# Spreading the weight sums of a decoder block over two stages, and re-ordering the loads at its stage borders

## The chip, the cores and the metric

The kernel runs on the 8 cores of one Trainium2 chip, all with the same program and each on its own half sequence. The time is device microseconds of the slowest core. The runs of the kernel before gave 2135.8, 2138.62 and 2139.0 us.

## What is computed

```python
h = rmsnorm(x, pre_mix_norm)
q_r, k_r, v_r, g_r, q_s, k_s, v_s, gate_r, gate_s = split(h @ w_in)
y_r = (silu(g_r) * groupnorm(retention_chunkwise(q_r, k_r, v_r))) @ w_ret_out
y_s = swa_gqa_sinks(q_s, k_s, v_s) @ w_swa_out
x = x + rmsnorm((sigmoid(gate_r) * y_r + sigmoid(gate_s) * y_s) @ w_out, post_mix_norm)
u = square(relu(rmsnorm(x, pre_mlp_norm) @ w_up))
x = x + rmsnorm(u @ w_down, post_mlp_norm)
```

4 sequences of 8192 rows of 1024, 4 retention heads (128 keys, 256 values), 8 window heads of 64 with 2 key heads, window 128, hidden width 4096. A core has 4096 rows. The core with the second half of a sequence needs the retention state of the first half, and every core runs the code for it.

## The kernel before

There is no planner: each engine's program is written out by hand, and semaphores join them. Five stages follow one another on every engine.

**Prefix** (`pe_prefix`, `act_prefix`, `dve_prefix`, `pool_prefix`, `sp_prefix`). 32 chunks of 128 earlier rows make the state. POOL's queue loads pairs of chunks, cast to bf16, into the ring `xb`; PE transposes a chunk (`tr`), multiplies it with `wk` (`keys`), and adds outer products in groups of four chunks (`outer`). `wk` is `wkf`, the f32 key weights that SP loads first, times a gain. POOL's queue also loads the parts of `winA`, the weights of the next stage; its `pool_prefix` holds the order. SP's queue loads the value weights (`wvf`) and the constants.

**Mixers** (`pe_first` and so on). 32 chunks; each projects, makes retention and window scores, outputs and the new state. In a chunk POOL runs `sink_shift`, `sums(c, 0, 3)`, two issues of the gate weights `wg` (chunks 0 to 7), `group_root`, `sums(c, 3, 5)`, a row norm, `copies`, and `state_copy` of the state for the next chunk. `group_root` gives the factors with which DVE makes `ret` (L908), and PE's `kv` (L701) waits for `ret`, since it writes the banks that `ret` reads. SP's queue transposes the probabilities (`PTs`, L1124) that PE's `win_out` (L691) reads.

**Weight sums.** The up and down products are done in blocks with 7 products for 8 (Strassen-like, after Winograd), and their weights are sums of weight blocks: 32 sections, 16 of `w_up` and 16 of `w_down`. A section is a load of 1 MB f32 (`win`, or `vin` in the merge), five sums and two copies on POOL, and a store of 0.9 MB bf16 (`wu_s` or `wv_s`). Sections 0 to 23 are done in the mixers, one in each of chunks 0 to 23, with one buffer `wout`: the first sum of a section waits for the store of the section before. Sections 24 to 31 (`down_weights`) are done in groups 1 to 8 of the merge.

**Merge** (`pe_second` and so on). 16 groups of 256 rows. PE's order is merge(g,0), out(g-1), merge(g,1), merge(g,2), merge(g,3); a merge makes two gates and two mixes for a quarter of the columns, DVE multiplies them (`t`), and POOL adds them into `mT` (L1366). out(g) (L1224) needs all four `mT` of g, the last from its seventh matmul on. SP loads the transposed rows of the next group, stores `out` and `h_s`, and loads the residual rows.

**Up and down.** 64 steps of 7 products (L1503), which store `u_s` by SP's queue, and 16 groups of 7 products (L1780). The summed weights come back as `wu` (8 parts) and `wv` (7 parts), the activations by `uT`.

Four places where stages meet are touched. Group 0 of the merge is loaded (`sp_group(sp, 0)`) in chunk 30, and `wo` is issued there by POOL's queue. At the end of the merge SP issues `wu` 3 to 7 and then the transpose `hT` of 512 rows. At the end of the up stage SP issues `wv` 1, 2, 3, 7, 6 and the second `uT`.

## Time and profile before

| | |
|---|---|
| median of 3 runs | 2138.62 us (2135.8 to 2139.0) |
| the profiled execution | 2139.91 us, span 2138.2 us on its slowest core |
| the cores' spans | 2113.5 to 2138.2 us |
| granted TensorE clock | 0.978 to 0.983 |
| busy on the slowest core | PE 93%, DVE 54%, POOL 40%, ACT 37% |
| PE idle in all | 148.6 us |

Times in the trace count from the span's start on the slowest core, core 1. The stages there: prefix to 174.3, chunk 0 of the mixers from 191.8, chunk 31 from 774.6, merge to 1304.3, up to 1713.1, down to the end. In a row of the timeline stand start, duration, engine, line, operation, output and inputs, shape, count, and in brackets the idle time of that engine before it and what ended it. "SPq" is a DMA's issue by SP.

### The profile page before, as it was taken

The numbers are of one execution on the slowest core, as the hardware profiler recorded it, in microseconds if no ns is written. First come the engines' busy times: TensorE is split into PE (matmuls) and PEld (weight loads), VectorE is DVE, ScalarE is ACT, GpSimd is POOL, SyncE is SP. The second block draws the span as 40 slices with busy tenths as digits, with TensorE's granted clock in tenths as the row PEclk, the third lists the DMA queues.
The fourth block names the chain that finished last, engine by engine and source line by source line (L and its number), as shares of the span: only waits on it lengthen the run. The fifth ranks groups of instructions, "written<-read, shape, count | busy, mean of one in ns | idle before, by whom it ended". The sixth has DMA issues, their size and how long they took to land.

```text
span 2138.2 us, 49640 instructions; the slowest of 8 cores (2113.5 to 2138.2 us)
## 1 busy us (share of the span) xinstructions
PE 1989.6 (93%) x16556; PEld 1382.4 (65%) x16556; DVE 1157.2 (54%) x1963; ACT 791.0 (37%) x1756; POOL 846.5 (40%) x1072
## 2 busy tenths in 40 slices
PE   4889988999999989999999999899999959999997
PEld 2445656666666758767778777788888824444443
DVE  2675555666666643434444435566666635555554
ACT  3453434554445532322323333455555511111111
POOL 2312465665663223535532223455555512111221
PEclk9999999999999999999999999999999989999999
DMA  8976999998997877587666557433333694455541
GB/s 148 176 114 133 221 222 212 229 229 226 227 224 169 149 131 182 172 234 188 170 156 169 139 129 230 150 109 105 105 109 107 214 320 168 167 178 177 179 168 69
DMA packets 372392, 369.04 MB, mean 173 GB/s; under 512 B 247600, under 2 KB 303024, under 8 KB 368176
## 3 DMA queue, kind: packets, MB, share of 16 engines
q1 hardware_dynamic: 355696, 342.27, 58.2%
q0 software_dynamic: 16448, 23.60, 7.7%
q8 instruction: 139, 2.28, 0.5%
q14 instruction: 109, 0.89, 0.2%
HBM read 204.58 MB, written 125.83 MB: 155 GB/s over the span
## 4 chain that ended last, share of the span: by engine, by line
PE 68%; DMA 13%; POOL 7%; SPq 4%; issue 4%; DVE 3%; ACT 0%; DVEq 0%; POOLq 0%; ACTq 0%
PE bank L1503 17%; PE bank L1780 17%; PE bank L1170 15%; PE bank L1224 5%; PE bank L565 5%; POOL wout L1019 5%; DMA wu_s<-wout 3%; PE bank L559 3%; DMA wv_s<-wout 3%; PE bank L385 2%; PE bank L375 2%; DMA uT<-u_s 2%; DMA xb<-xprev 1%; SPq L1419 1%; DMA PTs<-P 1%
## 5 line engine op out<-in xcount | busy, mean ns | idle before, releaser
L1503 PE MATMUL bank<-hb,wu 128*128 128x256 bf16 x2560 | 303.9, 273 | 3.7 <-DVE ud L1630 1.9
L1780 PE MATMUL bank<-wv,uc 128*128 128x512 bf16 x1280 | 284.0, 381 | 18.4 <-ACT junk L1825 15.5
L1503 PEld LDWEIGHTS bank<-hb,wu 128*128 128x128 bf16 x2560 | 250.3, 98 | 37.1 <-issue 7.2
L565 PE MATMUL bank<-winA,xT 128*128 128x512 bf16 (+1 forms) x1288 | 257.1, 356 | 0.0
L1170 PE MATMUL bank<-xTg,wg 128*128 128x256 bf16 x2048 | 236.5, 274 | 1.9 <-DMA xTg<-xs_s 1.9
L1780 PEld LDWEIGHTS bank<-wv,uc 128*128 128x128 bf16 x1280 | 125.6, 98 | 171.7 <-issue 22.7
L1170 PEld LDWEIGHTS bank<-xTg,wg 128*128 128x128 bf16 x2048 | 200.9, 98 | 30.6 <-issue 2.9
L559 PE MATMUL bank<-xT,winA 128*128 128x128 bf16 x3336 | 202.4, 219 | 0.0
L559 PEld LDWEIGHTS bank<-xT,winA 128*128 128x128 bf16 x3336 | 189.1, 98 | 7.4
L565 PEld LDWEIGHTS bank<-winA,xT 128*128 128x128 bf16 x1288 | 116.5, 100 | 115.3 <-issue 14.1
L1689 POOL TENSOR_TENSOR uo<-u 128x512 bf16<-128x512 f32 x128 | 133.6, 1044 | 145.0 <-ACT u L1558 86.3
L1019 POOL TENSOR_TENSOR wout<-win 128x512 bf16<-128x512 f32 x120 | 165.3, 1401 | 23.7 <-DMA wu_s<-wout 16.5
L1366 POOL TENSOR_TENSOR mT<-t,t 128x512 bf16<-128x512 f32 x64 | 81.1, 1266 | 227.5 <-DVE t L1328 227.5
L1503 PE MATMUL bank<-hT,wu 128*128 128x256 bf16 x1024 | 133.5, 274 | 9.2 <-ACT ud L1554 9.2
L1914 POOL TENSOR_TENSOR dss<-dss 128x1 f32<-128x1 f32 x32 | 10.7, 334 | 323.3 <-ACT junk L1825 322.3
L795 ACT ACTIVATE P<-bank,nm 128x256 bf16<-128x256 f32 x256 | 100.3, 475 | 89.5 <-DVE nm L890 89.5
L1170 PE MATMUL bank<-retTg,wro 128*128 128x256 bf16 x1024 | 123.7, 275 | 6.2 <-DMA swaTg<-swa_s 6.1
L1780 PE MATMUL bank<-wv,uT 128*128 128x512 bf16 x512 | 117.0, 382 | 3.2 <-DMA wv<-wv_s 3.2
L1224 PE MATMUL bank<-wo,mT 128*128 128x512 bf16 x512 | 113.3, 379 | 1.1 <-POOL mT L1366 1.1
L1503 PEld LDWEIGHTS bank<-hT,wu 128*128 128x128 bf16 x1024 | 100.4, 98 | 21.3 <-issue 9.4
L1170 PEld LDWEIGHTS bank<-retTg,wro 128*128 128x128 bf16 x1024 | 100.5, 98 | 20.0 <-issue 7.7
L1325 DVE TENSOR_TENSOR t<-bank,sgr 128x512 f32<-128x512 f32 x64 | 44.2, 691 | 127.5 <-PE bank L1170 127.5
(139 smaller groups left out, 3095.4 us busy)
## 6 DMA issues: line engine op xcount, KB each, us to landing
u_s<-uo SPq DMA_DIRECT2D x128, 256.0 KB, 2.3
uT<-u_s SPq DMA_DIRECT2D x16, 2048.0 KB, 8.6
xin<-x SPq DMA_DIRECT2D x32, 512.0 KB, 5.5
win<-w_up SPq DMA_DIRECT2D x64, 256.0 KB, 6.8
xres<-x SPq DMA_DIRECT2D x32, 512.0 KB, 5.2
out<-xres SPq DMA_DIRECT2D x32, 512.0 KB, 3.3
cx<-out SPq DMA_DIRECT2D x16, 1024.0 KB, 5.4
out<-cx SPq DMA_DIRECT2D x32, 512.0 KB, 2.6
```

The costliest lines, as they stand in the source:

```text
L375: ins = pe.matmul(bank[2 + i % 2][:], lhsT=pxT[i % 2][:, k, :], rhs=wk[:, k, :], start=(k == 0), stop=(k == 7))
L559: ins = pe.matmul(bank[b][:, t * 128:(t + 1) * 128], lhsT=lhs(k), rhs=xT[c % 3][:, k, :], start=(k == 0), stop=(k == 7))
L565: ins = pe.matmul(bank[b][:, off:off + n], lhsT=xT[c % 3][:, k, :], rhs=winA[:, k, c0:c0 + n], start=(k == 0), stop=(k == 7))
L795: ins = act.activation(out=P[:, half, g * 2 + r, :], in_=bank[(6 if half == 0 else 4) + g][:, r * 256:(r + 1) * 256], func=AF.Exp, scale=- ...
L1019: pool.tensor_tensor(out=wout[:, p - 1, :], in0=t[:, a, :], in1=t[:, b, :], op=op).then_inc(po_wp, 1)
L1170: ins = pe.matmul(bank[b][:, t * 256:(t + 1) * 256], lhsT=w[:, k, c0 + t * 128:c0 + (t + 1) * 128], rhs=src[:, k, :], start=(k == 0), stop ...
L1224: ins = pe.matmul(bank[4 + 2 * cc + ct][:], lhsT=mT[g % 2][:, dt, cc * 128:(cc + 1) * 128], rhs=wo[:, dt, ct * 512:(ct + 1) * 512], start= ...
L1325: dve.tensor_tensor(out=t1[n % 2][:], in0=bank[2][:], in1=sgr[n % 2][:], op=ALU.mult).then_inc(ve_t1, 1)
L1366: pool.tensor_tensor(out=mT[g % 2][:, 2 * j:2 * j + 2, :].rearrange("p k t -> p (k t)"), in0=t1[n % 2][:], in1=t2[n % 2][:], op=ALU.add).t ...
L1503: ins = pe.matmul(bank[b][:, t * 256:(t + 1) * 256], lhsT=wu[q][:, p - 1, k, t * 128:(t + 1) * 128], rhs=rhs(k), start=(first and t == 0 a ...
L1689: pool.tensor_tensor(out=uo[n % 3][:, k, i, :], in0=src[n % 2][:], in1=src[n % 2][:], op=ALU.mult).then_inc(po_q, 1)
L1780: ins = pe.matmul(bank[b][:], lhsT=lhs(k // 2, k % 2), rhs=wv[p][:, k, :], start=(first and k == 0), stop=(k == 15), skip_group_check=not ...
```

## The change

Sections 0 to 12 are done in the mixers, each over two chunks: an even chunk makes two sums ahead of the group root and two behind it, an odd chunk one ahead and the two copies behind. The gate weights `wg` are issued once a chunk over 16 chunks. Sections 13 to 31 are done in the merge: 13 in group 0, then two a group to group 9, one behind the inverse roots as before and one between merge(g,2) and merge(g,3). In the prefix `xb` has 8 slots for 6; the loads of pairs 1 to 3 wait for the halves of `wkf`; the key columns of `winA` are cast by POOL from `wkf` and not loaded; the other weight loads and SP's constants are placed elsewhere. `sp_group(sp, 0)` moves to chunk 29, the `wo` loads to the start of POOL's merge. ScalarE's queue issues `wu` 3 to 7. `wv` 1, 2 and 3 are issued one step earlier each, as are `wv` 4, 5 and the first `uT`; some buffers lie elsewhere for it.

```diff
-NDF = 8
+NSF = 13
...
         def load(p):
-            if p >= 6:
-                pool.wait_ge(pe_pn, 8 * ((p - 6) // 2 + 1))
+            if p >= 8:
+                pool.wait_ge(pe_pn, 8 * ((p - 8) // 2 + 1))
...
-        for p in range(16):
-            if p >= 3:
-                pool.wait_ge(pe_ptr, 2 * (p - 3) + 1)
+        load(0)
+        pool.wait_ge(ld_wkf[0], 64)
+        load(1)
+        pool.wait_ge(ld_wkf[1], 64)
+        load(2)
+        load(3)
+        for k in range(8):
+            pool.tensor_copy(out=winA[:, k, KR:KR + 512], in_=wkf[:, k, :]).then_inc(po_kr, 1)
...
+        for p in range(4, 16):
+            pool.wait_ge(pe_ptr, 2 * (p - 4) + 1)
             load(p)
-            if p == 3:
+            if p == 5:
                 weights(ld_ksvs, KS, KS + 256)
...
-            if p == 5:
+            if p == 6:
                 weights(ld_qr, QR, QR + 512)
-            if p == 7:
-                weights(ld_kr, KR, KR + 512)
-            if p == 9:
+            if p == 8:
...
-            if p == 13:
+            if p == 14:
                 weights(ld_gr, GR + 512, GR + 1024)
...
         for c in range(NT):
+            s = c // 2
             sink_shift(c)
-            if c < 16 + NDF:
-                sums(c, 0, 3)
-            if c < 8:
...
+            if s < NSF:
+                sums(s, 0, 2) if c % 2 == 0 else sums(s, 4, 5)
+            if c < 16:
+                k, hf = divmod(c, 2)
...
             group_root(c)
-            if c < 16 + NDF:
-                sums(c, 3, 5)
+            if s < NSF:
+                sums(s, 2, 4) if c % 2 == 0 else copies(s)
...
-            if c == NT - 2:
-                pool.wait_ge(pe_g, 2 * NT)
-                pool.wait_ge(pe_kv, 2 * (NT - 1))
-                pool.wait_ge(po_sb, NT)
-                for k in range(8):
-                    pool.dma_start(out=wo[:, k, :], in_=w_o_d[k * 128:(k + 1) * 128, :]).then_inc(ld_wo, 16)
...
+            if c % 2 == 0 and c // 2 + 1 < NSF:
+                sp_part_load(sp, c // 2 + 1, win[(c // 2 + 1) % 2])
+            if c == NT - 3:
...
+            if c % 2 == 1 and c // 2 < NSF:
+                sp_part_store(sp, c // 2, wout)
...
+        act.wait_ge(st_wp, 16 * 32)
+        act.wait_ge(pe_ys, 4 * NG)
+        load_wu(act, 3)
+        load_wu(act, 4)
         out(NG - 1)
+        for q in range(5, 8):
+            load_wu(act, q)
...
+        for k in range(8):
+            pool.dma_start(out=wo[:, k, :], in_=w_o_d[k * 128:(k + 1) * 128, :]).then_inc(ld_wo, 16)
         for g in range(NG):
             merge(g, 0)
             if g >= 1:
                 inv_root(2 * g - 2)
                 inv_root(2 * g - 1)
-            if 1 <= g <= 8:
-                down_weights(NDF + g - 1)
+            if 1 <= g <= 9:
+                sums(NSF + 2 * g - 1)
             merge(g, 1)
             merge(g, 2)
             if g >= 1:
                 pool_x1_root(pool, 2 * g - 2)
+            if g <= 9:
+                sums(NSF + 2 * g)
             merge(g, 3)
...
-        sp.wait_ge(pe_ys, 4 * NG)
-        for q in range(3, 7):
-            sp_wu(sp, q)
-        sp.wait_ge(pe_z, 2 * NT)
-        sp_wu(sp, 7)
+        sp.wait_ge(pe_yr, 4 * NG)
         sp_hT(sp, 1)
...
-            if n == NQ - 2:
+            if n == NQ - 3:
                 sp.wait_ge(pe_m, pe_at[NQ - 4, 6])
                 sp_wv(sp, 1)
-            if n == NQ - 1:
+            if n == NQ - 2:
                 sp.wait_ge(pe_m, pe_at[NQ - 3, 6])
                 sp_wv(sp, 2)
```

What POOL does in one of the mixers' first chunks, before (L1019 are the sums, L1038 the issues of `wg`, L1000 and L1002 the group root, L1024 the copies):

```order
L994 TENSOR_TENSOR es_70<-nm_68,nsink_60 128x8
L1019 TENSOR_TENSOR wout_175<-win_174 128x512 x3
L1038 DMA wg_79<-w_in 128x1024 x2
L1000 TENSOR_TENSOR gss_66<-gss_66,c_ge_59 128x4
L1002 TENSOR_TENSOR gss_66<-gss_66,nhalf_45 128x4
L1019 TENSOR_TENSOR wout_175<-win_174 128x512 x2
L976 TENSOR_SCALAR fss_62<-fss_62 128x1
L978 TENSOR_TENSOR fss_62<-fss_62,nhalf_45 128x1
L1024 CAST wout_175<-win_174 128x512 x2
L988 CAST Sbf_105<-S_92 128x1024
```

And in the changed kernel, an even chunk and the start of the odd one behind it (L1035 are the sums, L1055 the issue of `wg`, L1022 and L1024 the group root, L1040 the copies):

```order
L1016 TENSOR_TENSOR es_69<-nm_67,nsink_60 128x8
L1035 TENSOR_TENSOR wout_177<-win_175 128x512 x2
L1055 DMA wg_79<-w_in 128x1024
L1022 TENSOR_TENSOR gss_65<-gss_65,c_ge_59 128x4
L1024 TENSOR_TENSOR gss_65<-gss_65,nhalf_45 128x4
L1035 TENSOR_TENSOR wout_177<-win_175 128x512 x2
L998 TENSOR_SCALAR fss_61<-fss_61 128x1
L1000 TENSOR_TENSOR fss_61<-fss_61,nhalf_45 128x1
L1010 CAST Sbf_106<-S_92 128x1024
L1016 TENSOR_TENSOR es_70<-nm_68,nsink_60 128x8
L1035 TENSOR_TENSOR wout_177<-win_175 128x512
L1055 DMA wg_79<-w_in 128x1024
```

Ahead of the group root stand two sums and one issue, or one sum and one issue, where three sums and two issues stood.

POOL at the start of the merge, in the changed kernel: groups 0 and 1 (L1382 is the addition into `mT`, before L1366; L1390 to L1395 the inverse roots, L1404 and L1406 a section of the weight sums).

```order
L1409 DMA wo_80<-w_out 128x1024 x8
L1382 TENSOR_TENSOR mT_81<-t_124_167,t_126_169 128x512
L1382 TENSOR_TENSOR mT_81<-t_125_168,t_127_170 128x512
L1382 TENSOR_TENSOR mT_81<-t_124_167,t_126_169 128x512
L1404 TENSOR_TENSOR vout_188<-vin_186 128x512 x5
L1406 CAST vout_188<-vin_186 128x512 x2
L1382 TENSOR_TENSOR mT_81<-t_125_168,t_127_170 128x512
L1382 TENSOR_TENSOR mT_82<-t_124_167,t_126_169 128x512
```

Section 13 now stands between the third and the fourth `mT` of group 0, where nothing stood; the issues of `wo` stood ahead of the last `sink_shift` and `group_root` of the mixers.

ScalarE at the end of the merge, in the changed kernel (L1286 are the squares behind out(15), L1564 the first copy of the up stage):

```order
L1273 ACTIVATE sgs_163<-bank 128x512
L1430 DMA wu_191<-wu_s 128x7168
L1430 DMA wu_192<-wu_s 128x7168
L1286 ACTIVATE junk_46,bss_49<-bank 128x512 x2
L1286 ACTIVATE junk_46,bss_50<-bank 128x512 x2
L1430 DMA wu_193<-wu_s 128x7168
L1430 DMA wu_194<-wu_s 128x7168
L1430 DMA wu_195<-wu_s 128x7168
L1564 COPY ud_196<-bank 128x512
```

These five issues stood in SP's queue ahead of the transpose `hT`.

## Rows read from the trace of the kernel before

**Rows 1.** Windows over chunks 0-7, 8-23, 24-30: stretch, length, engines' busy us, clock, DMA, GB/s.

```profile
191.79:363.20 171.41, 148.35 (x1569) 97.85 (x1568) 93.31 (x208) 72.72 (x202) 97.53 (x122) 0.93 1.02 223
363.20:655.80 292.60, 277.43 (x3137) 190.84 (x3136) 187.42 (x416) 145.06 (x400) 181.45 (x208) 0.99 0.90 221
655.80:774.55 118.75, 118.64 (x1373) 83.47 (x1372) 80.03 (x182) 61.37 (x171) 27.68 (x51) 1.00 0.76 146
```

**Rows 2.** The timeline of chunk 21, which makes a section.

```profile
600.99 0.39 PE L639 MATMUL bank<-qrT,krT 128*128 128x128 bf16 x4
...
607.78 4.62 POOL L1019 TENSOR_TENSOR wout<-win 128x512 bf16<-128x512 f32 x3 [0.77 <-DMA wv_s<-wout]
...
612.36 0.20 POOL L1000 TENSOR_TENSOR gss<-gss,c_ge 128x4 f32<-128x4 f32 x1
...
615.00 0.38 PE L701 MATMUL bank<-v,kdec 128*128 128x256 bf16 x2 [0.82 <-DVE ret L908]
```

**Rows 3.** DMA issues of `wu_s` in chunks 0-7: count, KB, median us to landing.

```profile
wu_s<-wout SPq DMA_DIRECT2D x8, 896.0 KB, 9.2
```

**Rows 4.** The timeline of chunk 26, without a section.

```profile
689.81 0.22 PE L639 MATMUL bank<-qrT,krT 128*128 128x128 bf16 x1
...
698.73 0.20 POOL L1000 TENSOR_TENSOR gss<-gss,c_ge 128x4 f32<-128x4 f32 x1 [3.07 <-ACT junk L813]
...
702.74 0.60 PE L701 MATMUL bank<-v,kdec 128*128 128x256 bf16 x4
```

**Rows 5.** The timeline of PE in the prefix.

```profile
31.58 3.38 PE L375 MATMUL bank<-wk,pxT 128*128 128x512 bf16 x8 [17.70 <-DVE wk L425]
...
113.09 1.01 PE L364 MATMUL bank<-ident,xb 128*128 128x128 bf16 x8 [13.70 <-DMA xb<-xprev]
```

**Rows 6.** Windows in the prefix, columns as in Rows 1.

```profile
0.00:150.00 150.00, 105.61 (x643) 54.73 (x644) 83.05 (x184) 64.38 (x94) 41.19 (x78) 0.95 0.91 156
97.50:113.00 15.50, 1.89 (x9) 0.69 (x7) 4.62 (x9) 0.00 (x0) 0.00 (x0) 0.67 1.07 202
```

**Rows 7.** The timeline of POOL, PE and SP where mixers and merge meet.

```profile
775.38 4.38 POOL L1062 DMA_DIRECT2D wo<-w_out  x8 [0.57 <-POOL Sbf L988]
...
793.65 1.04 PE L691 MATMUL bank<-vs,PTs 128*128 128x65 bf16 x16 [9.22 <-DMA PTs<-P]
794.50 5.96 PE L1170 MATMUL bank<-xTg,wg 128*128 128x256 bf16 x32
...
814.63 0.94 SPq L1442 DMA_DIRECT2D vin<-w_down  x2
...
821.25 7.07 PE L1224 MATMUL bank<-wo,mT 128*128 128x512 bf16 x32
```

**Rows 8.** The issues there: count, KB, median us to landing.

```profile
vin<-w_down SPq DMA_DIRECT2D x2, 1024.0 KB, 7.9
```

**Rows 9.** The timeline of one merge group, POOL, PE and DVE.

```profile
885.90 7.07 PE L1224 MATMUL bank<-wo,mT 128*128 128x512 bf16 x32
...
895.76 6.18 POOL L1391 TENSOR_TENSOR vout<-vin 128x512 bf16<-128x512 f32 x5
...
903.95 1.27 POOL L1366 TENSOR_TENSOR mT<-t,t 128x512 bf16<-128x512 f32 x1
...
908.62 1.28 DVE L1297 SCALAR_TENSOR_TENSOR hrow<-xres,css,gpl 128x1024 bf16<-128x1024 f32 x1 [2.56 <-POOL css L1354]
```

**Rows 10.** The timeline of SP, ACT and PE behind the merge.

```profile
1305.56 29.59 SPq L1419 DMA_TRANSPOSE hT<-h_s  x1
...
1342.39 0.63 ACT L1578 ACTIVATE uo<-u 128x512 bf16<-128x512 f32 x1 [10.59 <-DMA u_s<-uo]
...
1343.64 0.80 PE L1503 MATMUL bank<-hT,wu 128*128 128x256 bf16 x3 [9.19 <-ACT ud L1554]
```

**Rows 11.** The timeline of PE where up and down meet.

```profile
1757.38 5.77 PE L1780 MATMUL bank<-wv,uc 128*128 128x512 bf16 x16 [15.45 <-ACT junk L1825]
```

**Rows 12.** A window ahead of it, columns as in Rows 1.

```profile
1662.00:1675.00 13.00, 12.86 (x119) 11.31 (x117) 7.34 (x11) 7.29 (x14) 6.24 (x6) 1.00 0.22 83
```

More of the change, by code:

```diff
@@ L349, in build, with part_at @@
     c_at = {5: 1, 1: 2, 2: 3, 7: 4, 6: 5}
+    UP_SUMS = ((1, 0, 3, ALU.add), (2, 1, 3, ALU.add), (5, 0, 2, ALU.add), (6, 1, 0, ALU.subtract),
+               (7, 2, 3, ALU.subtract))
+    UP_COPIES = ((3, 0), (4, 3))
+    DOWN_SUMS = ((1, 0, 3, ALU.add), (3, 1, 3, ALU.subtract), (4, 2, 0, ALU.subtract), (6, 0, 1, ALU.add),
+                 (7, 2, 3, ALU.add))
+    DOWN_COPIES = ((2, 0), (5, 3))
+    def part_at(s):
+        return 64 * (s // 2 + 1) if s < 16 else 512 + 16 * ((s - 16) // 2 + 1)
     def xT_at(c):
@@ L1017, in sums @@
             t = win[s % 2]
-            for p, a, b, op in (up_sums if s < 16 else down_sums)[lo:hi]:
+            for p, a, b, op in UP_SUMS[lo:hi]:
                 pool.tensor_tensor(out=wout[:, p - 1, :], in0=t[:, a, :], in1=t[:, b, :], op=op).then_inc(po_wp, 1)
@@ L1022, in copies @@
             t = win[s % 2]
-            for p, a in ((3, 0), (4, 3)) if s < 16 else ((2, 0), (5, 3)):
+            for p, a in UP_COPIES:
                 pool.tensor_copy(out=wout[:, p - 1, :], in_=t[:, a, :]).then_inc(po_wp, 1)
@@ L1453, in sp_second @@
         xres_load(1)
-        down_load(NDF)
-        down_load(NDF + 1)
-        sp.wait_ge(st_wp, 16 * (16 + NDF))
+        sp_part_load(sp, NSF, vin[NSF % 2])
+        sp_part_load(sp, NSF + 1, vin[(NSF + 1) % 2])
+        part(NSF)
         for g in range(1, NG):
@@ L1461, in sp_second @@
                 loads(g + 1)
[L1462 to L1465 removed]
+            if g <= 9:
+                part(NSF + 2 * g - 1)
             sp_h_store(sp, 2 * g - 2)
```

162 lines of the change are left out of this document (75 added, 87 removed).

## The prediction

> **What bounds the kernel now.** I read the windows by stage first, then PE's waits, then the timeline at each place where PE stands still. PE is idle for 148.6 us in all, so no more is to be had, and the question is where the idle time lies. [rows 1] gives the mixers: the reader is to see PE's busy time against the length. Chunks 24 to 30, without a section, take 118.75 us with PE busy for 118.64, that is 16.96 us a chunk. Chunks 8 to 23 take 292.6 us, 18.29 each; chunks 0 to 7, which also load `wg`, 171.41 us, 21.43 each at a DMA share of 1.02. At 16.96 the 31 chunks would take 525.8 us; they take 582.8, and 57.0 us is the ceiling of this part.
>
> Why a chunk with a section is longer stands in [rows 2, 4]. Count from the retention scores (L639). Without a section the group root starts at +8.92, released by ACT, and `kv` (L701) follows at +12.93 with no wait. With one, the first sum waits 0.77 for the store, three sums take 4.62, the root starts at +11.37 and `kv` at +14.01. Root to `kv` is 2.64 us there, so a root up to 12.93 - 2.64 = +10.29 costs nothing, and 1.08 later costs about 1.5 us of period (18.46 for 16.96, since the second half of `kv` slips too). In the merge five sums take 6.18 us [rows 9], 1.24 each; three are 3.71, so 0.9 us of the 4.62 is a DVE instruction beside them.
>
> The prefix is in [rows 5, 6]: PE starts its keys at 31.58, 17.7 us late, for `wk`, and stands 13.7 us for an `xb` pair at 113. DMA was busy 91% of the first 150 us and over 100% in that stall. The borders are in [rows 7, 10, 11]: 9.22 us for `PTs`, 9.19 for an `ud` behind a u store that SP held back for 29.59 us at `hT`, and 15.45 us behind the second `uT`.
>
> **The change part by part.**
>
> *Prefix.* `wkf` now shares the queues with one pair of `xb`, not three, and the KR load is gone. By the code the queues had 2 MB of `wkf`, four pairs of 1 MB and the `ksvs` weights, 1 MB, to bring in the 29 us before that, 0.25 MB a microsecond; now they have 2 MB and one pair ahead of `wk`, and part of a second. 3.5 MB take 14 us, the first issue and the scaling on DVE add some 6: `wk` at 20 for 31.6, -11.5. The 13.7 us stall, with some 1.7 of slow PE behind it (two instruction groups of [rows 5] take 3.38 and 1.01 where 1.89 and 0.61 are usual), was short lead: pairs were issued 2 to 3 chunks ahead of use, now 6 to 7, at 3.9 us a chunk. Without other limit: -26.9. But DMA was busy for 0.91 x 150 = 136.5 us [rows 6], and the KR load is 1 MB written of some 23 (156 GB/s), 6 to 7 us. The 130 us left must fit ahead of a last pair that PE would want by about 125. So 8 to 10 us come back as shorter stalls: **-18** (-8, if the queues stay the bound and only the start is gained in part, to -25).
>
> *Mixers.* An odd chunk has one sum and one issue ahead of the root: 1.24 + 0.9, and 0.55 for the issue (4.38 for eight [rows 7]), from +6.0, done by +8.7, free: 17.0 us. An even chunk waits as before for the store, issued a microsecond ahead of the scores. It took 9.2 us in chunks 0 to 7 [rows 3]; with half the section and half the `wg` traffic I take 8, as in chunk 21, where the first sum starts at +6.8. Sums from +7.1, two are 2.5 + 0.9, `wg` 0.55: root at +11.1, 0.8 late, with the slip of 0.4 a chunk of 18.2. From chunk 16 there is no `wg`: 17.4. Sum: 8 x 17.0 + 8 x 18.2 + 5 x 17.0 + 5 x 17.4 + 5 x 16.96 = 538.4, and 2 for chunk 0, whose first load is no earlier. 582.8 - 540.4 = **-42** (-32 at a store of 9.2 in all even chunks, -50 at 7).
>
> *Mixers to merge.* [rows 7]: `PTs` of chunk 31 were issued into the four MB of `wo` and three transposes. `wo` now goes out behind the last group root, at about 785, and the transposes a chunk earlier. `win_out` goes from 793.65 to about 785.5, and the gates behind it lose their slow start (5.96 us, where 32 such matmuls at the usual 114 ns take 3.66): -10. Against it stands section 13, ahead of the fourth `mT` of group 0. Its load is issued behind SP's transposes and residual rows, at 814.63 in the old kernel [rows 7], now some 8 us earlier but beside `wo`: 806 to 809. Landing takes 7.9 [rows 8] and more as four pieces: 816 to 819. The section takes 8.19 (895.76 to 903.95 [rows 9]), the addition 1.27: 826 to 828. PE, 10 us ahead, wants it at 811.3 + 1.3 = 812.6, so it stands for 13 to 16 us and then runs slow for 2. Old start of out(0) 821.25, new end of the stall some 827 less the 1.3 already done, and 2 slow: **+7** (-5 with the load landed by 806, +14).
>
> *Groups 1 to 9.* Here the second section hides behind PE, or doesn't. Count from the end of out(g-1), 892.97. The third `mT` is added by +14.6, a root ends at +15.5, the section ends at +23.7 and the fourth addition at +25.0. PE starts out(g) four merges of 6.11 us later, at +24.45, and wants the fourth `mT` 6 of its 32 matmuls (6.91 us) later, at +25.75. 0.7 us is left, out of 31.36. Behind POOL wait `hrow` of the odd chunk, its store and the reload of `xres`, each some 4 us later than now; no row prices that, and it is in the upper bound. DVE's `hrow` (1.28 us, `xres` and `gpl` as inputs) starts just as the section does, and by the 0.9 us of [rows 2] may hold POOL for 0.9: then 0.2 is lost a group. DMA carries one MB in and 0.9 out more in each group. **+3** (0 to +20, 2.2 a group).
>
> A rule of the Trainium skill bears on this. Its page SBUF — State Buffer, section Who interferes with whom, says that a DVE instruction with two SBUF inputs and a GpSimd instruction that reads SBUF lock each other out for a whole instruction. That would make it 1.28 for 0.9 and +5 for +3.
>
> *Merge to up.* SP no longer issues `wu` 3 to 7 ahead of `hT`; the u stores are no longer held for 29.59 us, and the 9.19 of [rows 10] goes. ACT issues three of them ahead of its first `ud` copy, some 1 us on PE's path. **-8** (-3, if the transpose is as slow beside them, to -10).
>
> The Trainium skill, DMA: Bandwidth & Descriptors, section Issuing engines are not separate DMA queues, says that DMAs of several engines share the same 16 DMA engines and only issue time is saved. By it the bytes ahead of `hT` stay, and this part would be worth 3 to 4, not 8.
>
> *Up to down.* The `wv` loads start a step of 6.1 us earlier, into queues that were 22% busy [rows 12], so the second `uT` has one part of 2 MB less ahead of it. The 15.45 us stall [rows 11] and the shorter ones before it shrink together by that: **-5** (-2 to -8).
>
> **Sum.** -18 - 42 + 7 + 3 - 8 - 5 = -63. The profiled execution took 2139.9 us, 1.3 above the median of the three runs: 2077 against its own time, and 2076 against the median.
>
> **The rivals.**
> - *The prefix and the even chunks stay bound by DMA.* For it: a share of 1.02 and 1.07 [rows 1, 6], and that the wait for the store is where it was. Against it: both lose traffic. Then -8, -32, +10, +8, -5, -3: -30, about 2109.
> - *Section 13 is hidden and nothing is lost in the merge.* The load of group 0 lands early, as transposes go quicker without `PTs` beside them. -22, -46, -5, 0, -9, -6: -88, about 2051.
> - *POOL becomes the bound of the merge, and the kernel is slower.* The place is the section ahead of the fourth `mT` in groups 1 to 9. The hand is 0.7 us; it costs more than all gains (70 us without this term) when each of the nine stands over 7.8 + 0.7 us, as when `vin` lands 8 us behind its use or the queues delay `xres` by a third of a group. Against it: `vin` is issued a group ahead, and POOL's sections (16.4 us), additions (5.1) and roots (some 4) fill 25 of 31 us. At 9 us a group: +81 - 70, about 2150.
> - *The sections' place does nothing*, since something else sets 18.3 us a chunk: [rows 4] speak against it, a chunk without them runs at PE's own length. Then only prefix and borders are left, and the merge loses: near 2130.
>
> **How the numbers follow.** The likeliest, 0.58, gives 2076, its own range 2062 to 2092. DMA-bound: 0.19; all hidden: 0.13; POOL bound and slower: 0.06; no gain in the mixers: 0.04. The range reaches to the first two rivals, 2050 to 2108. A measurement can tell 0.2%, 4 us, from no change: faster 0.92, within it 0.02, slower 0.06.
>
> **What would show it.** Right: chunks in pairs, 18.2 and 17.0, to chunk 15, then 17.4 and 17.0; keys from 20; PE's wait for `PTs` at 1 to 2 us; a PE wait of 13 to 16 us for `mT` in front of out(0); under 0.5 us for `mT` in groups 1 to 9; no wait of ACT for a u store behind the merge; the last big PE stall near 10 us. Wrong: chunks at 18.3 still, PE waits for `mT` or for `xTg` in each group, or a prefix that ends behind 168.

## The result, and the profile after

The changed kernel takes 2116.8 and 2124.4 us, the kernel before 2135.8 to 2140.4. The ratio is **0.9916** (95% interval 0.9888 to 0.9945), that is 18 us less. I had forecast 2076 us, 63 less. (In three further executions of the changed kernel a die ran at a lower clock and took 2210 to 2264 us; they are left out.) On another chip the same kernel gave 0.9852 (0.9814 to 0.9889), 32 us less. The two differ by more than their common noise, and I use the first where I compare with the forecast. On both the gain is a fraction of what was forecast.

All eight cores do the same work, so stages are compared as means over the eight cores of the profiled execution, between marks on PE: the first keys, the end of the prefix, the retention scores of chunks 0, 8, 16, 24, 30 and 31, the start of out(0), the end of out(15), the last `wu` and the last `wv` product. The columns are: before; the change; the change on the second chip; and three kernels of the experiments, which are told below. e5 to e8 ran on that second chip, e9 to e12 on a third. e1, e3 and e4 share a chip, e13 and e14 have one each, and the changed kernel wasn't run beside them.

```
stage, us               before  change  again(e5)   e7     e9    e14
prefix                  173.6   152.7   150.0     150.0  149.8  151.9
to scores 0              17.4    17.4    17.4      17.4   17.4   17.4
chunks 0 to 7           168.3   146.1   143.4     137.5  137.8  136.9
chunks 8 to 15          144.6   149.6   145.1     136.2  137.1  137.3
chunks 16 to 29         246.2   237.7   237.6     237.9  238.5  237.6
chunk 30                 16.9    22.8    23.0      17.2   17.1   17.1
to the start of out(0)   47.2    45.4    44.6      45.4   40.0   39.8
out(0) to out(15)       479.3   507.9   502.4     489.8  493.4  490.2
up                      408.2   405.9   407.1     409.3  406.0  405.6
down                    412.3   409.3   408.5     408.8  407.2  408.6
```

The windows of core 0 after the change, over chunks 0 to 7, 8 to 23, and 24 to 29 and a little of 30 (columns as in [rows 1], to which they answer; the third stretch there goes to the end of chunk 30):

```profile
168.80:315.80 147.00, 138.76 (x1570) 95.43 (x1569) 95.09 (x208) 72.79 (x202) 63.49 (x86) 0.99 0.94 190
315.80:603.20 287.40, 275.11 (x3138) 191.70 (x3137) 193.32 (x417) 145.21 (x400) 122.76 (x161) 0.99 0.81 181
603.20:716.00 112.80, 112.03 (x1327) 80.03 (x1326) 76.02 (x168) 59.66 (x168) 35.03 (x57) 1.00 0.83 154
```

POOL's busy time fell from 97.5 to 63.5 us in the first stretch, the DMA share from 1.02 to 0.94, and PE still lacks 8.2 us there and 12.3 in the second. What PE waited for in chunks 0 to 15 stands in its waits (us in total, times, longest):

```profile
PE bank L713 <- DMA PTs<-P: 17.9, 12, 3.0
PE bank L723 <- DVE ret L930: 2.0, 2, 1.6
```

The old wait (`kv` behind `ret`, [rows 2]) is gone: 25.1 us a core before, 0.7 after. A new one is there, 3.1 before and 17.6 after: `win_out` for the second `PTs` transpose. The timeline of one odd chunk shows who stands beside it, first POOL, then SP, then PE:

```profile
344.71 0.65 POOL L1055 DMA_DIRECT2D wg<-w_in  x1
...
345.62 1.23 SPq L1133 DMA_TRANSPOSE PTs<-P  x1
...
352.69 1.03 PE L713 MATMUL bank<-vs,PTs 128*128 128x65 bf16 x16 [2.48 <-DMA PTs<-P]
```

The `wg` piece (0.5 MB read, 256 KB written) goes out 0.9 us ahead of the transpose and lands at 351.7; the transpose lands at 352.5, after 6.8 us. The first one of the chunk took 3.1. This chunk is one of the worse: over all cores the second transpose lands after a median of 4.7 us in even chunks with a piece and 5.5 in odd ones, and after 3.3 in chunks 16 to 23, which have none.

The prefix (PE's first keys, and its waits up to 160; they answer to [rows 5]):

```profile
19.74 3.57 PE L389 MATMUL bank<-wk,pxT 128*128 128x512 bf16 x8 [5.87 <-DVE wk L440]
```
```profile
PE bank L378 <- DMA xb<-xprev: 16.2, 3, 12.0
PE bank L389 <- DVE wk L440: 5.9, 1, 5.9
```

Keys from 19.7, where 31.6 stood. The waits for `xb` are 16.1 us over the cores, 23.6 before. Chunk 30, and the start of the merge ([rows 7]), PE and POOL:

```profile
725.87 1.04 PE L713 MATMUL bank<-vs,PTs 128*128 128x65 bf16 x16 [7.42 <-DMA PTs<-P]
...
768.50 1.85 PE L1179 MATMUL bank<-xTg,wg 128*128 128x256 bf16 x10 [3.71 <-DMA xTg<-xs_s]
```
```profile
780.33 1.46 PE L1233 MATMUL bank<-wo,mT 128*128 128x512 bf16 x6
792.28 7.75 PE L1233 MATMUL bank<-wo,mT 128*128 128x512 bf16 x26 [10.48 <-POOL mT L1382]
```
```profile
783.66 6.14 POOL L1404 TENSOR_TENSOR vout<-vin 128x512 bf16<-128x512 f32 x5 [22.71 <-DMA vin<-w_up]
...
790.87 2.48 POOL L1382 TENSOR_TENSOR mT<-t,t 128x512 bf16<-128x512 f32 x2
```

Section 13 lands at 783.5, POOL has waited 22.71 us for it, and out(0) stands 10.48 us behind its sixth matmul. That is the forecast stall. The wait of 9.22 us for `PTs` in chunk 31 is now one of 7.42 in chunk 30: the group transposes moved a chunk earlier, and there they meet the last pieces of `wro` and `wso`. `swaTg`, issued at 706.3, landed after 14.3 us, and the first `PTs` behind it after 11.9. Between chunk 31 and out(0) stands a wait that the kernel before hasn't: 5.6 us over the cores (0.1 before) for the transposes of group 1, of which the row at 768.50 shows one. Their `xTg`, issued at 757.5 behind the eight `wo` loads and three norm rows, lands after 10.8 us.

The rest of the merge, PE's waits from 793 to 1285, and windows of three of the groups with two sections (the one left out has a DMA share of 0.88) and of one without:

```profile
PE bank L1179 <- DMA xTg<-xs_s: 11.2, 7, 3.3
PE bank L1179 <- DMA swaTg<-swa_s: 10.6, 7, 3.2
```
```profile
895.50:930.10 34.60, 31.63 (x258) 24.84 (x256) 14.55 (x18) 9.72 (x20) 25.22 (x28) 1.00 1.01 261
...
964.60:1001.10 36.50, 33.19 (x258) 25.86 (x256) 16.66 (x19) 9.84 (x20) 25.37 (x28) 0.95 1.09 268
1001.10:1038.40 37.30, 33.21 (x258) 25.60 (x256) 15.34 (x19) 9.72 (x20) 25.37 (x28) 0.96 0.87 233
1104.00:1135.60 31.60, 31.60 (x261) 25.25 (x260) 14.92 (x20) 9.60 (x20) 10.72 (x17) 1.00 0.60 160
```

POOL is busy for 25 of 35 us, so it isn't full, and there is no wait for `mT` in these groups. PE waits for the transposes of its own inputs, and the DMA share is 0.87 to 1.09. The share alone doesn't tell the two kernels apart: in three windows of such groups before, on core 0, it is 0.67 to 0.87, and PE lacks 0 to 0.7 us there, where it lacks 2.8 to 4.1 now. Behind the longer waits PE also runs slower: the two windows with a granted clock of 0.95 and 0.96 have it busy for 33.2 us, the others for 31.6 to 31.7. Between 960 and 1033 the issues land like this (count, KB, median us from issue to landing):

```profile
vin<-w_down SPq DMA_DIRECT2D x5, 1024.0 KB, 12.5
wv_s<-vout SPq DMA_DIRECT2D x4, 896.0 KB, 11.9
xres<-x SPq DMA_DIRECT2D x5, 512.0 KB, 11.4
...
wu<-wu_s SPq DMA_DIRECT2D x1, 1792.0 KB, 17.5
xTg<-xs_s SPq DMA_TRANSPOSE x2, 9.0
```

The same stretch before has 8.0 us for `xTg`. Over all cores and groups 2 to 9 the three transposes of a group, which SP issues one behind another, are each a little slower: `xTg` lands after 7.8 us, 6.4 before, and `swaTg`, the last, is issued 25.6 us after the start of out(g-1), 23.9 before.

Behind the merge, first PE, then DVE, and the issues between 1262 and 1330; they answer to [rows 10]:

```profile
1312.89 1.01 PE L1513 MATMUL bank<-hb,wu 128*128 128x256 bf16 x4 [8.42 <-DVE ud L1640]
```
```profile
1308.94 1.41 DVE L1322 SCALAR_TENSOR_TENSOR btmp<-bank,bss,gpm 128x512 f32<-128x512 f32 x2 [9.32 <-DMA xres<-x]
```
```profile
wu<-wu_s ACTq DMA_DIRECT2D x5, 1792.0 KB, 14.9
...
hT<-h_s SPq DMA_TRANSPOSE x1, 29.8
```

ScalarE's wait for a u store is gone, and PE still stands 8.42 us where it stood 9.19. The last reload of `xres`, issued at 1291.6, lands at 1308.8 behind two `wu`; DVE waits for it in order, and the `ud` that PE needs is behind it.

### The profile page after: what moved, and what is told of

The parts are those of the page before. It is cut to its first block, busy times and chain, and to the rows that moved or that the text cites. A ratio compares the mean times of both kernels' runs of the same rounds, so it can differ in the third digit from the quotient of the medians.

```text
span 2122.6 us, 49634 instructions; the slowest of 8 cores (2091.5 to 2122.6 us)
## 1 busy us (share of the span) xinstructions
PE 1988.4 (94%) x16556; PEld 1384.5 (65%) x16556; DVE 1179.3 (56%) x1963; ACT 791.5 (37%) x1756; POOL 852.5 (40%) x1072
## 4 chain that ended last, share of the span: by engine, by line
PE 73%; DMA 12%; SPq 6%; DVE 3%; issue 3%; POOL 1%; ACT 0%; DVEq 0%; POOLq 0%; ACTq 0%
PE bank L1513 18%; PE bank L1790 17%; PE bank L1179 11%; PE bank L587 8%; PE bank L581 7%; PE bank L1233 4%; DMA PTs<-P 4%; SPq L1082 2%; DMA xres<-x 2%; PE bank L389 2%; PE bank L399 2%; DMA xb<-xprev 1%; SPq L1083 1%; DMA uT<-u_s 1%; DMA swaTg<-swa_s 1%
## 5 line engine op out<-in xcount | busy, mean ns | idle before, releaser
L1513 PE MATMUL bank<-hb,wu 128*128 128x256 bf16 x2560 | 304.6, 274 | 10.6 <-DVE ud L1640 8.9
L1790 PE MATMUL bank<-wv,uc 128*128 128x512 bf16 x1280 | 283.1, 380 | 15.9 <-ACT junk L1835 15.3
L587 PE MATMUL bank<-winA,xT 128*128 128x512 bf16 (+1 forms) x1288 | 252.4, 352 | 0.1
L1382 POOL TENSOR_TENSOR mT<-t,t 128x512 bf16<-128x512 f32 x64 | 80.9, 1265 | 147.1 <-DVE t L1343 147.1
L1404 POOL TENSOR_TENSOR vout<-vin 128x512 bf16<-128x512 f32 x95 | 128.7, 1387 | 22.7 <-DMA vin<-w_up 22.7
L1233 PE MATMUL bank<-wo,mT 128*128 128x512 bf16 x512 | 115.5, 384 | 11.6 <-POOL mT L1382 11.6
L1312 DVE SCALAR_TENSOR_TENSOR hrow<-xres,css,gpl 128x1024 bf16<-128x1024 f32 x32 | 48.9, 1528 | 121.6 <-POOL css L1369 121.6
L1633 DVE TENSOR_TENSOR uc<-uT 128x2048 bf16<-128x2048 bf16 x80 | 98.0, 1242 | 23.2 <-DMA uT<-u_s 23.2
```

What stands on the lines that cost most here:

```text
L587: ins = pe.matmul(bank[b][:, off:off + n], lhsT=xT[c % 3][:, k, :], rhs=winA[:, k, c0:c0 + n], start=(k == 0), stop=(k == 7))
L1233: ins = pe.matmul(bank[4 + 2 * cc + ct][:], lhsT=mT[g % 2][:, dt, cc * 128:(cc + 1) * 128], rhs=wo[:, dt, ct * 512:(ct + 1) * 512], start= ...
L1312: dve.scalar_tensor_tensor(out=hrow[c % 2][:], in0=xres[c % 2][:], scalar=css[c % 4][:, 2:3], in1=gpl[:], op0=ALU.mult, op1=ALU.mult).then ...
L1382: pool.tensor_tensor(out=mT[g % 2][:, 2 * j:2 * j + 2, :].rearrange("p k t -> p (k t)"), in0=t1[n % 2][:], in1=t2[n % 2][:], op=ALU.add).t ...
L1404: pool.tensor_tensor(out=o[:, p - 1, :], in0=t[:, a, :], in1=t[:, b, :], op=op).then_inc(po_wp, 1)
L1513: ins = pe.matmul(bank[b][:, t * 256:(t + 1) * 256], lhsT=wu[q][:, p - 1, k, t * 128:(t + 1) * 128], rhs=rhs(k), start=(first and t == 0 a ...
```

## The experiments

The means of PE's waits over the eight cores, which the expectations speak of, with what releases them (the changed kernel is e5 and e11 on the second and third chip; in the kernel before the rows for `xTg` and `swaTg` and for `ud` are 4.8 and 10.6; chunks 0 to 15, chunk 30 on, merge from out(0), up):

```
                       change  e1    e3    e5    e7    e8    e9   e10   e11   e12   e13   e14
PTs, chunks 0-15        17.6  13.7  14.0  11.8   1.6   6.2   3.1   2.2  15.5  13.9   2.9   2.3
PTs, chunks 16-29        0.6   0.8   0.9   0.6   0.7   7.9   1.4   1.0   0.5   1.1   0.7   0.6
PTs, chunks 30 and 31    5.7   5.3   4.9   6.0   1.9   1.7   1.8   1.9   5.4   5.7   1.6   1.7
mT, merge               12.2   1.1  12.2  12.8   1.1  12.5   1.1   1.1  12.4  12.1   1.1   1.1
xTg+swaTg, merge        16.4  14.1   8.1  11.6   9.4   5.5   9.3   8.0  11.4   6.5   9.6  14.4
t, merge                 0     2.8   0     0     3.0   0     7.0   8.9   0     0     8.2   0
ud, up                   8.5   8.9   9.2   9.7  10.6   9.0   6.5   6.8   9.6   9.1   6.5   6.7
```

**e1: the second section last.**

```
+            merge(g, 3)
+            if g >= 1:
+                pool_x1_root(pool, 2 * g - 1)
             if g <= 9:
                 sums(NSF + 2 * g)
-            merge(g, 3)
-            if g >= 1:
-                pool_x1_root(pool, 2 * g - 1)
```

> The changed kernel with one edit: in each group of the merge POOL does the second section behind the fourth mT and the x1 root of the odd chunk, not ahead of them (section 13 of group 0 too). Numbers to go by, means over the cores of the changed kernel: PE waits 12.2 us for mT (10.5 to 13 of it at out(0)) and 16.4 us for xTg and swaTg in the merge (4.8 in the kernel before). Theory A (the queues: section loads and stores make the transposes of the next group land late): the wait at out(0) goes, -10 to -12 us, and the waits for xTg and swaTg stay at 13 to 18. Theory B (POOL: the late odd hrow, its store and the late reload of xres hold back SP, and with it the transposes): both go, -22 to -26 us in all, xTg and swaTg under 6.

Measured: 0.9834 (0.9816 to 0.9852). PE's waits in the merge on core 6:

```profile
PE bank L1179 <- DMA xTg<-xs_s: 10.4, 8, 3.7
PE bank L1179 <- DMA swaTg<-swa_s: 8.1, 7, 2.5
PE bank L1179 <- DVE t L1340: 3.8, 1, 3.8
PE bank L1233 <- POOL mT L1382: 1.1, 1, 1.1
```

The wait at out(0) is gone and the transposes are waited for 14.1 us, where the changed kernel has 16.4, 11.6 and 11.4 in its three profiled executions: theory A. What neither theory had is the single wait for `t`; e13 and e14 explain it. A kernel without the loads of sections 15 to 31 (e2) was planned beside this one and gave no measurement; e8 (c) answers its question with three quarters of the loads of the down sections left out.

**e3: one operation a section.** Six of the seven operations of sections 15 to 31 are left out.

```
-            for p, a, b, op in UP_SUMS if s < 16 else DOWN_SUMS:
+            n = 5 if s < NSF + 2 else 1
+            for p, a, b, op in (UP_SUMS if s < 16 else DOWN_SUMS)[:n]:
...
-            for p, a in UP_COPIES if s < 16 else DOWN_COPIES:
+            for p, a in (UP_COPIES if s < 16 else DOWN_COPIES)[:n // 2]:
```

> The changed kernel with one operation of POOL for each of sections 15 to 31 instead of seven (1.2 us instead of 8.2; the other six results are left out), all loads and stores kept. Theory A (queues): PE's waits for xTg and swaTg stay at 13 to 18 us, since the queues carry the same. Theory B (POOL): they fall to under 6. The wait at out(0) stays under both (sections 13 and 14 are whole).

Measured: 0.9843 (0.9822 to 0.9865), waits for `xTg` and `swaTg` 8.1 us (14.1 in e1 on the same chip). Between the two theories, so I ran it again beside the changed kernel:

> The changed kernel once more, as the base of the stages on this chip for the run with one operation a section. Waits for xTg and swaTg in the merge 11 to 17 us.

> The changed kernel with one operation of POOL for each of sections 15 to 31 instead of seven (the other results are left out), on the same chip as its base. If POOL's length has a share in the waits for xTg and swaTg, they are 3 to 6 us under the base's; if the queues alone set them, within 1.5 us of it.

One execution each. The merge on core 3, changed kernel (e11) and one operation (e12):

```profile
PE bank L1179 <- DMA swaTg<-swa_s: 10.5, 7, 2.5
PE bank L1179 <- DMA xTg<-xs_s: 3.6, 4, 2.6
```
```profile
PE bank L1179 <- DMA swaTg<-swa_s: 3.9, 4, 2.4
PE bank L1179 <- DMA xTg<-xs_s: 1.9, 2, 1.7
```

Over the cores 11.4 became 6.5: POOL's length has a share of 4 to 5 us. (Cores 0 and 1 of e12 had a granted clock of 0.81 in the first groups and waited less for it; its other six have 7.4.) The traces show a way from POOL to the transposes. SP issues them behind its second store of `out`, which waits for DVE's last additions into `xres`, and these run beside the first section's sums. One pair of them on core 3, e11 and e12:

```profile
896.01 2.34 DVE L1328 TENSOR_TENSOR xres<-xres,btmp 128x512 f32<-128x512 f32 x2
```
```profile
886.51 1.34 DVE L1328 TENSOR_TENSOR xres<-xres,btmp 128x512 f32<-128x512 f32 x2
```

Over all cores and groups 2 to 9 `xTg` is issued 18.2 us after the start of out(g-1) in e11 and 17.5 in e12, and lands after 7.3 us in both. e1, which only moves the second section, leaves the first beside these additions, and has 18.2 too. That the 0.7 us a group are the whole share is not shown.

**e4: sections spread** over groups 0 to 12, two in odd groups, one in even, `wu` 2 and the first `hT` two groups later.

```
-            if g <= 9:
-                sums(NSF + 2 * g)
+            if g in SECOND:
+                sums(SECOND[g])
```

> The changed kernel with the 19 sections of the merge spread over groups 0 to 12: one in group 0, two in odd groups, one in even ones (two a group up to 9 before); wu 2 and the first hT two groups later. Theory A (queues): a group carries 3 MB of sections in two groups for 4, the waits for xTg and swaTg fall from 16.4 to 6 to 10 us, and what is left stands in the odd groups; -6 to -10 us against the changed kernel. Theory B (POOL): each odd group loses as much as now, even ones nothing: 16.4 times 6/9, 11 us, -5. The wait at out(0) stays.

Measured: 0.9911 (0.9876 to 0.9945). The waits for `xTg` and `swaTg` were 13.2 us (mean over cores 0 to 5; 6 and 7 had a granted clock of about 0.8 in the first groups), less than the 16.4 of the first chip and more than the 11.6 of e5: nothing gained that I can tell. But the place speaks. Between the starts of two out() on core 1 lie 31 to 32 us where one section is made; the two longest, 36.6 and 39.2, are those with two sections and a `wu` load.

**e5: the changed kernel on the second chip.**

> The changed kernel itself, on the chip of the runs beside it, so that their stages have a base. 0.985 to 0.995 of the kernel before; PE waits 14 to 18 us for PTs in chunks 0 to 15, 16 for xTg and swaTg in the merge, 11 to 13 for mT at out(0), 8 to 9 for ud behind the merge, 5 to 10 for PTs in chunk 30.

0.9852 (0.9814 to 0.9889), a little better than expected; 11.8 us for `PTs` and 11.6 for the transposes, both some 5 less than on the first chip, the stall at out(0) and the one behind the merge the same.

**e6: the prefix part alone**, on the kernel before (the diff's lines of `pool_prefix`, `sp_prefix`, `dve_prefix` and the two further `xb`).

> The kernel before with the prefix part of the change alone. If the stages are independent, the 21 us that the prefix lost in the stage table are kept to the end: 0.990 (0.988 to 0.992), and the mixers are at 576 us as before. Rival: chunks 0 to 7 gain by themselves in the change through what the prefix leaves in the queues (146 us for 168), then they are shorter here too, and the ratio is under 0.985.

0.9909 (0.9879 to 0.9939). Chunks 0 to 7 took 167.3 us, as before. The prefix's 21 us arrive at the end whole, and no more.

**e7: e1 and one edit in each of four stages.** `wu` 2 and the first `hT` go out a group later as well.

```
-            if c < 16:
-                k, hf = divmod(c, 2)
...
             if c + 1 < NT:
                 state_copy(c + 1)
+            if c < 16:
+                k, hf = divmod(c, 2)
...
-            if c == NT - 3:
+            if c == NT - 2:
...
-            if g == 3 or g == 5:
-                load_wu(sp, g // 2 - 1)
-            if g == 11:
+            if g == 10 or g == 11:
+                load_wu(sp, g - 10)
+            if g == 12:
...
-        load_wu(act, 3)
-        load_wu(act, 4)
         out(NG - 1)
-        for q in range(5, 8):
+        for q in range(3, 8):
```

> The kernel of e1_section_last with one edit more in each of four stages. (a) Mixers: the wg piece of a chunk is issued behind all of POOL's sums and the state copy. Theory: the piece stands beside the second PTs transpose; then PE's wait for PTs in chunks 0 to 15, 13.7 us, falls under 4, -8 to -12 us. Rival, all traffic counts: it stays. (b) Chunk 30: the transposes of group 0 one chunk later; wait for PTs in chunk 30 (5 us) gone, but one of 1 to 5 us in chunk 31: -2 to -5 net. (c) Merge: wu 0 and 1 are loaded in groups 10 and 11, not 3 and 5. Queues theory: PE's waits for xTg and swaTg fall from 14 to 5 to 8 us; POOL theory: they stay. (d) Behind the merge: ScalarE issues wu 3 and 4 behind out(15) and not ahead; the reload of xres for chunk 31 lands in 6 to 8 us for 15 to 17, and the 9 us wait for ud falls under 2. In all 0.970 of the kernel before (0.966 to 0.976).

0.9708 (0.9661 to 0.9755). (a) held: on core 4, the worst, PE waited 6.2 us for `PTs` in chunks 0 to 15, over the cores 1.6, and 16 chunks took 273.7 us where the changed kernel takes 288.5 to 295.7. (b) held: chunk 30 17.2 us, 22.8 before the edit. (c) is open: 9.4 us, above the 5 to 8 expected; 14.1 was e1's on another chip, and the changed kernel has 11.6 on this one (e5). (d) failed: PE still lost 9 us, in another place. ScalarE, PE and the issues between 1218 and 1268 on core 1:

```profile
1264.33 0.63 ACT L1586 ACTIVATE uo<-u 128x512 bf16<-128x512 f32 x1 [12.45 <-DMA u_s<-uo]
```
```profile
1265.58 1.86 PE L1511 MATMUL bank<-hT,wu 128*128 128x256 bf16 x8 [11.06 <-ACT ud L1562]
```
```profile
wu<-wu_s ACTq DMA_DIRECT2D x5, 1792.0 KB, 23.3
u_s<-uo SPq DMA_DIRECT2D x7, 256.0 KB, 13.6
```

The reload came in time, and the u stores, 256 KB each, took 13.6 us behind 9 MB of `wu`. In the changed kernel the reload paid for these five, and here the stores do: the small transfer that is issued behind them.

**e8: another edit in each of four stages.** In (c) three quarters of each down section's load are left out.

```
-            if c < 16:
-                k, hf = divmod(c, 2)
+            if c < 8 or 16 <= c < 24:
+                k, hf = divmod(c if c < 8 else c - 8, 2)
...
-            if 0 <= w < 4:
+            if 0 <= w < 3:
...
-            sp.dma_start(out=t[:].rearrange("p (i h) c -> p i (h c)", i=2),
+            sp.dma_start(out=t[:].rearrange("p (i h) c -> p i (h c)", i=2)[:, :, 0:128],
...
-        sp_hT(sp, 1)
         sp_x1_store(sp, NT - 2)
+        sp_hT(sp, 1)
```

> The changed kernel with another edit in each of four stages, to be read by stage. (a) wg pieces in chunks 0 to 7 and 16 to 23, none in 8 to 15: if the wait for PTs comes of the piece beside it, it moves to chunks 16 to 23 (1 us a chunk) and chunks 8 to 15 take 140 us (149.6); if all traffic counts, 16 to 23, which carry less, stay at 135.5. (b) wro and wso in chunks 26 to 28, four DMAs each, none in 29 with the transposes of group 0: the PTs wait in chunk 30 falls from 5.7 to under 2 us. (c) In the merge the down sections' loads carry a quarter of the columns (128 of 512; the rest of vin is what was there before, so the weights are wrong), POOL and stores unchanged: queues theory, waits for xTg and swaTg 16.4 to 7 or less; POOL theory, 14 or more. (d) The second hT is issued between the last two x1 stores, so behind the reload of xres and the wait for it: the 8.5 us wait for ud stays, since the wu pieces of ScalarE are what the reload waits behind, and not hT.

0.9789 (0.9742 to 0.9837). All four as the first theory had them. The windows of core 2 over chunks 0 to 7, 8 to 15 and 16 to 23:

```profile
169.60:312.30 142.70, 136.81 (x1569) 94.97 (x1568) 95.14 (x208) 72.74 (x202) 63.46 (x86) 1.00 0.89 198
312.30:449.30 137.00, 135.69 (x1570) 95.44 (x1569) 96.78 (x209) 72.61 (x200) 58.87 (x77) 1.00 0.74 183
449.30:590.00 140.70, 136.63 (x1570) 94.91 (x1569) 96.24 (x209) 72.61 (x200) 63.94 (x85) 1.00 0.84 188
```

Chunks 8 to 15 without `wg` take 136.9 us over the cores, chunks 16 to 23 with it 142.6 (135.5 without): the wait goes with the piece. The merge waits for its transposes 5.5 us where e5 on the same chip has 11.6: half of it is the loads.

**e9: e7, with `wu` paced** and the transposes of group 1 ahead of the norm rows.

```
         out(NG - 1)
-        for q in range(3, 8):
-            load_wu(act, q)
+        load_wu(act, 3)
...
             if n == 0 or n == 1:
                 act_x1(act, NT - 2 + n)
+            if n < 4:
+                load_wu(act, 4 + n)
```

> The kernel of e7_four_edits with two edits more. (a) ScalarE issues wu 3 behind out(15) and wu 4 to 7 one a step in the first four steps of up, not all five at once. In e7 the u stores landed in 12 to 16 us behind the 9 MB of wu, ScalarE stood 12 us for a slot of uo, and PE 9 us. Theory (bytes ahead in the shared queues): the stores land in under 6 us, PE's wait of 9 us falls under 2, the stage up goes from 409 to 401 us. Rival: the late pieces are late themselves, PE waits for ld_wt at n = 5 to 7, nothing gained. (b) SP issues the transposes of group 1 ahead of the three norm rows at the start of the merge: PE's wait for xTg, 6.3 us, falls by 1 to 2. In all 0.966 (0.962 to 0.970).

0.9682 (0.9641 to 0.9723). (b) gave more than expected: 6.3 us for `xTg` became 0.4, `swaTg` has 1.9, and the start of out(0) comes 5.4 us earlier. (a) gave half: on core 1 the u stores land in 8.4 us, and ScalarE's `ud` is waited for 4.3 us (4.8 over the cores). Seven cores have 403.5 us in the up stage for 409.3. The eighth, core 5, has 423.7, and it is the slowest core of this execution: `wu` 3 took 34.8 us to land there and the stores beside it up to 36. PE's rows on it:

```profile
1269.71 4.09 PE L1510 MATMUL bank<-hb,wu 128*128 128x256 bf16 x24 [16.37 <-issue]
1291.50 1.86 PE L1510 MATMUL bank<-hT,wu 128*128 128x256 bf16 x8 [8.96 <-ACT ud L1561]
```

That is the rival's picture: by the code the only transfer that the first of these products waits for is `wu` 3. The row names no releaser ("issue"), and the landing on record is 2.7 us behind PE's restart, so it is likely and not shown. Why the transfers of this core took up to three times as long is open; core 1 of e14 shows the same. The wait for `t` grew to 7.0.

**e10: e9, with sections spread** as in e4, and `wu` 0 to 2 in groups 10, 12 and 13.

> The kernel of e9_paced_wu with the 19 sections of the merge spread over groups 0 to 12 (two in odd groups, one in even), wu 0, 1 and 2 in groups 10, 12 and 13. In e7 9.4 us of waits for xTg and swaTg and 3.0 for t were left in groups 1 to 9, each with two sections. Queues theory: fewer double groups, 3 to 5 us less; rival: the wu loads now stand beside sections again in groups 10 and 12 and the odd groups keep their waits: no gain. 0.964 (0.960 to 0.970).

0.9683 (0.9643 to 0.9723): no gain. The transposes are waited for 8.0 us for 9.3, `t` 8.9 for 7.0.

**e13: e9, with only section 13 behind the fourth `mT`.**

```
-            if g <= 9:
-                sums(NSF + 2 * g)
             merge(g, 3)
+            if g == 0:
+                sums(NSF)
```

> The kernel of e9_paced_wu with the section behind the fourth mT in group 0 alone; in groups 1 to 9 the second section is back ahead of the fourth mT, as in the change. In e9 PE waited 7.0 us in the merge for t1 and t2, which DVE could not write since POOL did its section ahead of the first addition of the next group; the changed kernel has no such wait and, apart from out(0), under 1 us for mT. Theory (the free time ahead of the fourth mT is enough, 0.7 us, and only group 0 lacks it): the 7.0 us for t go, mT stays near 1 us, xTg and swaTg stay at 9 us, the merge is 5 to 7 us shorter: 0.965 (0.962 to 0.968). Rival: with the rest of POOL a section later hrow, its store and xres come later, and what t gave back returns as waits for xTg and swaTg: 0.968.

0.9706 (0.9690 to 0.9722), no gain, and the theory is wrong: the 8.2 us for `t` stay. POOL on core 7:

```profile
754.13 6.15 POOL L1401 TENSOR_TENSOR vout<-vin 128x512 bf16<-128x512 f32 x5 [17.23 <-DMA vin<-w_up]
...
761.35 1.26 POOL L1379 TENSOR_TENSOR mT<-t,t 128x512 bf16<-128x512 f32 x1
```

```profile
PE bank L1179 <- DVE t L1337: 8.5, 1, 8.5
```

It is section 13's load again. Put behind the fourth `mT`, the section holds up the first addition and the roots of group 1, and PE waits once, 8.5 us, for `t`.

**e14: no section in group 0**, all of them one place later.

```
-            if 1 <= g <= 9:
-                sums(NSF + 2 * g - 1)
+            if 1 <= g <= 10:
+                sums(NSF + 2 * g - 2)
...
-            if g == 0:
-                sums(NSF)
+            if 1 <= g <= 9:
+                sums(NSF + 2 * g - 1)
```

> The kernel of e13_only_first_moved with no section in group 0: section 13 is the first one of group 1, behind the inverse roots of group 0, and each later one moves up by one place, the last to group 10. In e13 POOL stood 17 us for the load of section 13, and behind it the first addition of group 1 and the inverse roots of group 0; PE waited 8.2 us for t1 and t2 there. Theory (the late load is the cost, and the place only chooses who pays): the 8.2 us go, at most 2 come back as the section waits for vin behind the roots; merge 487 to 489 us for 495, 0.967 (0.964 to 0.969). Rival (POOL has too little time in the first groups, whenever the load lands): a wait for t or mT of 4 us or more stays in groups 1 and 2, 0.970.

0.9671 (0.9649 to 0.9693), about 70 us under the kernel before and the lowest ratio of all, though e9 and e10 (0.9682, 0.9683) can't be told from it. The wait for `t` is gone and the merge 5.1 us shorter than in e13 (490.2 for 495.3), as expected. The waits for the transposes are 14.4 us for 9.6, of which the expectation said nothing, and whose growth I leave open (e13 and e14 ran on two chips, and the changed kernel alone differs by 5 us there between chips); here core 6:

```profile
PE bank L1179 <- DMA swaTg<-swa_s: 12.6, 7, 2.6
PE bank L1179 <- DMA xTg<-xs_s: 3.0, 4, 1.8
```

## Why the forecast was right in direction and wrong in size

Forecast term, and what the stage table gives for it (before to change, means over the cores; they add up to -19):

- **Prefix, -18: -20.9.** Right, in both of its parts: the keys come 12 us earlier (forecast 11.5), and the stalls for `xb` shrink by 7.5 of 23.6 us (forecast 5 to 7), as the correction for the queues had it. e6 shows that it adds to the rest.
- **Mixers, -42: -19.8, the largest miss.** The freed root did what was said: the wait for `ret` fell from 30.4 to 0.7 us, and chunks 16 to 23 run at 16.9 us, better than the 17.4 and 17.0 forecast. The failing step is "`wg` 0.55" for a chunk with a piece of it. I costed that piece by its issue on POOL alone and didn't ask what its 0.5 MB meets when it lands. It now goes out beside the second `PTs` transpose in 16 chunks, in the odd ones 1.0 us ahead of it and in the even ones 1.3 us behind (medians); before, the two pieces of a chunk went out 3.3 and 4.0 us behind it, in eight chunks. The sign that I named, a `PTs` wait of 1 to 2 us, came out at 17.6 in chunks 0 to 15 alone, and the chunks don't alternate 18.2 and 17.0. Chunks 0 to 15: forecast 281.6 (with chunk 0's 2 us 283.6), measured 295.7. e7 (a) takes the piece away from there and the stage is 273.7; e8 (a) moves it to other chunks and the wait goes along. Chunk 30 adds 5.9, and 6.8 are no fault of the change: the 582.8 us that I started from are those of core 1, the slowest, and the mean over the cores is 576.0.
- **Mixers to merge, +7: about +9 and the 5.9 of chunk 30.** The mechanism at out(0) was right: section 13's load, 10.5 us of wait for 13 to 16 forecast. The failing step is the -10 ahead of it. The 9.22 for `PTs` I let vanish. Of the 9.2 us that went from chunk 31 over the cores, 5.9 came back in chunk 30, with the transposes that stand there now and `wro` and `wso` that still come in, and 5.6 as waits for group 1's transposes behind `wo`. e7 (b) and e8 (b) each remove the first, by either side, and e9 (b) most of the second.
- **Groups 1 to 9, +3: +17.5** (28.6 less the 11.1 more for `mT`). The free time of 0.7 us that I worked out was right: no `mT` wait in these groups. Of the 17.5 us, 11.6 are more waits for transposes; a part of the rest is PE's slower clock behind the stalls, 1.6 us in each of two groups on core 0. The failing step is the sentence "DMA carries one MB in and 0.9 out more in each group", to which I gave no price. The transposes of a group land later with them, and PE waits. e8 (c) halves the wait by leaving out bytes, and e12 takes 4 to 5 us by leaving out POOL's work, a share that the prediction gave to `hrow` and not to the additions ahead of the transposes. What moving `wu` gives (e7 (c)) is open.
- **Merge to up, -8: -2.3.** By the bytes it was known. The rule that I weighed, in the Trainium skill, DMA: Bandwidth & Descriptors, section Issuing engines are not separate DMA queues, says that another issuing engine saves issue time only. The trace agrees: `hT` still lands after 29.8 us beside the `wu` that ScalarE issues, and PE's wait went from ScalarE to DVE (9.19 to 8.42) and in e7 back to ScalarE (11.06). By it I had 3 to 4, and chose 8; the failing step is that the 9.19 would go. e9 shows that pacing the 9 MB, not the engine that issues them, gets some of it.
- **Up to down, -5: -3.0.** Inside its range, but not by the step forecast. The large stall, which was to shrink to near 10 us, is 15.3 over the cores, 16.0 before; what shrank are the short ones for `wv`, 6.0 to 3.3.

Two sums of the prediction are loose, and neither bears on the miss: 0.2 us in nine groups come to 1.8 and stand as 3, and the gains without the groups come to 66 us, where the rival on POOL has 70.

Of the rivals, "the sections' place does nothing" has the nearest number (2130) by luck: the mixers did gain, and the old wait is gone. By mechanism the DMA-bound one was nearest (-30, 2109). It had the cause and named the wrong place: it put the price on the section's store, which lands in 5.3 to 5.8 us in the mixers now (medians over the cores; 8.7 in chunks 0 to 7 before), not on transposes beside it. What would show the prediction wrong was named rightly: PE waits for `xTg`, seven times in the merge on core 0.
